# A decoder layer on one core: x transposed as it lands, its root applied behind the first products, the first weight halves in another order

## The chip, the cores and the metric

The kernel runs on one core of a Trainium2 chip. The metric is the device time of one launch in microseconds (us), lower is better.

The engines have queues of their own: TensorE (PE; its weight loads are PEld), VectorE (DVE), ScalarE (ACT), GpSimd (POOL), and SyncE (SP), which here only issues DMAs. They meet at semaphores: an instruction waits until a counter has reached a value, and each engine works strictly through its own list.

## The reference

```python
def rmsnorm(x, g):
    y = xf * lax.rsqrt(jnp.mean(xf * xf, axis=-1, keepdims=True) + EPS)
    return (y * g.astype(jnp.float32)).astype(x.dtype)
...
    h = rmsnorm(x, norm_mix[l])
    (c_q, c_kv, k_r, sg_u, sg_v, cb, cc, ch, ga, gb, gc) = split_cols(h @ w_in[l], IN_SIZES)
    y_a = mla_branch(c_q, c_kv, k_r, cos, sin, ...) @ w_a_out[l]
    y_b = spatial_gating_branch(sg_u, sg_v, sg_norm[l], w_s[l], b_s[l]) @ w_b_out[l]
    y_c = short_conv_branch(cb, cc, ch, conv_w[l]) @ w_c_out[l]
    merged = jax.nn.sigmoid(ga) * y_a + jax.nn.sigmoid(gb) * y_b + jax.nn.sigmoid(gc) * y_c
    x = x + merged @ w_o[l]
    h = rmsnorm(x, norm_ffn[l])
    x = x + hier_moe(h, ...)
return rmsnorm(x, final_norm)
```

x is 256 tokens by 1024 channels in float32, one layer. `w_in` has 1024 rows. `mla_branch` normalizes `c_q` (384 columns) and `c_kv` (256) by their own means, multiplies them up to queries, keys and values, and attends over 8 heads. `spatial_gating_branch` is `gelu(u) * (w_s @ rmsnorm(gelu(v)) + b_s)`. `short_conv_branch` is `cb * conv3(cc * ch)`, a convolution over three tokens. `hier_moe` sends each token through two of 32 experts.

## The kernel before

The 256 tokens are two tiles of 128 (`T` = 2). All large products are made in three passes: each float32 operand is split into `hi` (rounded to the float32r format) and `lo` (the rest), and `three` (L1221) adds hi*hi, hi*lo and lo*hi into one PSUM bank. A weight comes in halves of up to 128 x 2048 values, numbered `n`. SyncE loads half n into `raw` (6 slots), ScalarE writes `w_hi` from it (`split_hi`, L554), VectorE writes `w_lo` = raw - hi (`split_lo`, L797), TensorE multiplies. `w_hi` and `w_lo` have 3 slots each, so `split_hi(n)` waits until half n-3 is used (`half_used`). The loops of ScalarE and VectorE over n split half n+2 (`AHEAD`), and other work is put in by hand at certain n, so the code's order is each engine's order.

The halves before are q, q, kv, kv (numbers 0 to 3, `H_CQ` = 0, `H_CKV` = 2), then `cb` 4 and 5, `cc` 6 and 7 (`H_CC`), the up-projections of q and kv 8 to 10, `ch` 11 and 12, the gating's v and u 13 to 16, the gates and output products from 17, `w_o` from 35, then the experts. q and kv are made by tokens (`by_token`: x stands, the weight streams 384 or 288 columns); `cb`, `cc` and `ch` by channels (`by_channel`: the weight stands, 256 tokens stream).

At the start x is loaded in two tiles (L426), ScalarE takes the sums of squares (`squares`, L557), VectorE the mean (`mean_square`, L807), GpSimd the power -1/2 (`root`, L498), VectorE one Newton step (`refine`, L815 to L817). VectorE scales tile 0 of x (L823), ScalarE tile 1 (L567), both into `xn`. TensorE transposes `xn` (L1344), VectorE multiplies by the gain (`h_f`, L830), ScalarE rounds that to `hT_hi` (L573), and VectorE subtracts (`hT_lo`, L838). GpSimd issues twelve small loads (L503) behind its first power. The rotary angles are a chain of small VectorE steps (L844 to L858), and ScalarE takes their sine (L606).

Behind `cb` TensorE transposes two small weights (L1356, L1358) and the normalized q and kv (`cn`, L1368, ten of them). VectorE copies the first out of PSUM as `taps` and `wsT` (L934, L935). The last two transposes of `cn` go into the bank in which the taps stand, so they wait for that copy.

`PAD` (L63) is an unused tile ahead of TensorE's operands which sets their addresses to whole kilobytes.

## Time and profile before

| | us |
|---|---|
| three runs | 558.82, 559.22, 560.92 |
| median | 559.22 |
| the profiled execution | 560.72 |
| its span (first to last instruction) | 559.0 |
| TensorE busy | 536.9 (96%) |
| VectorE busy | 420.7 (75%) |
| ScalarE busy | 348.7 (62%) |
| GpSimd busy | 29.4 (5%) |

What lies around the span is 560.72 - 559.0 = 1.7 us. A row of the timeline gives the start of an instruction and its duration, both in us; an engine may start the next one a little before the last has ended. `x4` says that several like ones were merged. A float32 product (not a transpose, and not in float32r) shows as two records. In square brackets stands how long the engine was idle before it, and what ended that.

### The profile page before, as it was taken

How to read it: one execution, taken by the hardware profiler on the slowest of the kernel's cores; microseconds unless marked ns; L12 is line 12 of the kernel's file. 1: busy time of each engine (PE TensorE's matmuls, PEld its weight loads, DVE VectorE, ACT ScalarE, POOL GpSimd, SP SyncE). 2: the span in 40 equal slices, each digit the busy share in tenths (PEclk: the TensorE clock that was granted, in tenths of full speed). 3: DMA queues.
4: the chain of work that ended last, by engine and by line, in shares of the span. 5: the costliest groups of instructions: out<-in, count | busy, mean ns of one | idle time of the engine just before them, and what ended most of it. 6: DMA issues, size and time to landing. Idle time of an engine off the chain costs nothing.

```text
span 559.0 us, 6839 instructions
## 1 busy us (share of the span) xinstructions
PE 536.9 (96%) x2743; PEld 457.9 (82%) x2743; DVE 420.7 (75%) x453; ACT 348.7 (62%) x370; POOL 29.4 (5%) x64
## 2 busy tenths in 40 slices
PE   2999999999999999999999999999999999999993
PEld 2999898888888888887888888888888888888881
DVE  3784467866556656678888978898889888888965
ACT  6553654864542535385687767777677777777743
POOL 5332000000000000012000000000000000000000
PEclk9999999999999999999999999999999999999997
DMA  8976564444444656473999987999979999799302
GB/s 295 378 243 202 199 224 150 151 151 150 151 150 151 222 158 221 153 303 134 348 336 381 361 312 294 383 365 372 340 287 351 370 382 358 251 361 375 142 0 78
DMA packets 35123, 143.02 MB, mean 256 GB/s; under 512 B 2872, under 2 KB 4976, under 8 KB 22672
## 3 DMA queue, kind: packets, MB, share of 16 engines
q1 hardware_dynamic: 34128, 141.30, 70.0%
q0 software_dynamic: 672, 1.24, 0.8%
q8 instruction: 23, 0.38, 0.3%
q14 instruction: 12, 0.10, 0.1%
q10 hardware_dynamic: 288, 0.00, 0.0%
HBM read 141.49 MB, written 1.05 MB: 255 GB/s over the span
## 4 chain that ended last, share of the span: by engine, by line
issue 53%; PE 42%; DMA 1%; ACT 1%; DVE 1%; POOL 1%; SPq 0%; POOLq 0%; DVEq 0%
PE ps L1221 37%; DMA raw<-in_w_in 1%; PE ps L1281 1%; PE ps L1303 1%; POOL sel L537 1%; PE ps L1392 1%; PE ps L1333 1%; ACT w_hi L554 1%; PE ps L1293 0%; PE ps L1326 0%; PE ps L1455 0%; PE ps L1311 0%; PE ps L1317 0%; DVE hT_lo L838 0%; PE ps L1368 0%
## 5 line engine op out<-in xcount | busy, mean ns | idle before, releaser
L797 DVE TENSOR_TENSOR w_lo<-raw,w_hi 128x2048 fp32r<-128x2048 f32 (+2 forms) x99 | 221.8, 2242 | 71.8 <-ACT w_hi L554 69.8
L554 ACT ACTIVATE w_hi<-raw 128x2048 fp32r<-128x2048 f32 (+2 forms) x99 | 185.4, 1877 | 90.5 <-PE ps L1221 89.5
L1221 PE MATMUL ps<-w_hi,xg_hi 128*128 128x512 f32 x192 | 77.0, 401 | 1.0 <-DVE xg_lo L1058 1.0
L1221 PE MATMUL ps<-w_hi,hT_hi 128*128 128x512 f32 (+2 forms) x192 | 74.8, 389 | 0.5 <-DVE hT_lo L838 0.5
L1221 PE MATMUL ps<-w_hi,xg_lo 128*128 128x512 f32 x192 | 75.2, 391 | 0.0
L1221 PE MATMUL ps<-w_lo,xg_hi 128*128 128x512 f32 x192 | 74.8, 390 | 0.0
L1221 PE MATMUL ps<-w_hi,hT_lo 128*128 128x512 f32 (+2 forms) x192 | 73.4, 382 | 0.0
L1221 PE MATMUL ps<-w_lo,hT_hi 128*128 128x512 f32 (+2 forms) x192 | 73.3, 382 | 0.0
L1221 PEld LDWEIGHTS ps<-w_hi,xg_hi 128*128 128x128 f32 x192 | 36.3, 189 | 8.2 <-issue 1.2
L1221 PEld LDWEIGHTS ps<-w_hi,xg_lo 128*128 128x128 f32 x192 | 36.0, 188 | 7.9
L1221 PEld LDWEIGHTS ps<-w_hi,hT_hi 128*128 128x128 f32 x192 | 36.9, 192 | 6.7 <-DVE hT_lo L838 0.9
L1221 PEld LDWEIGHTS ps<-w_hi,hT_lo 128*128 128x128 f32 x192 | 36.7, 191 | 6.4
L1221 PEld LDWEIGHTS ps<-w_lo,hT_hi 128*128 128x128 f32 x192 | 36.9, 192 | 5.9
L1221 PEld LDWEIGHTS ps<-w_lo,xg_hi 128*128 128x128 f32 x192 | 36.2, 188 | 6.6
L1221 PE MATMUL ps<-w_more,xg_hi 128*128 128x512 f32 x128 | 40.3, 396 | 0.0
L1221 PE MATMUL ps<-w_hi,hidT_hi 128*128 128x512 f32 x96 | 37.7, 392 | 0.0
L1221 PE MATMUL ps<-w_hi,hidT_lo 128*128 128x512 f32 x96 | 37.4, 390 | 0.0
L1221 PE MATMUL ps<-w_lo,hidT_hi 128*128 128x512 f32 x96 | 37.3, 389 | 0.0
L708 ACT ACTIVATE hidT_hi<-ps 128x256 fp32r<-128x256 f32 x32 | 12.4, 386 | 34.6 <-PE ps L1566 34.6
L797 DVE TENSOR_TENSOR w_more<-raw_more,w_more 128x2048 fp32r<-128x2048 f32 x12 | 27.5, 2292 | 4.6 <-ACT w_more L554 4.1
L797 DVE TENSOR_TENSOR w_lo<-raw_more,w_hi 128x2048 fp32r<-128x2048 f32 x12 | 27.5, 2292 | 3.2 <-ACT w_hi L554 2.7
L797 DVE TENSOR_TENSOR w_more<-raw,w_more 128x2048 fp32r<-128x2048 f32 x11 | 25.2, 2292 | 5.1 <-ACT w_more L554 5.1
(272 smaller groups left out, 905.7 us busy)
## 6 DMA issues: line engine op xcount, KB each, us to landing
raw<-in_w_gate_up SPq DMA_DIRECT2D x52, 1024.0 KB, 5.2
raw<-in_w_in SPq DMA_DIRECT2D x22, 1024.0 KB, 5.3
raw<-in_w_down SPq DMA_DIRECT2D x20, 1024.0 KB, 5.6
raw_more<-in_w_gate_up SPq DMA_DIRECT2D x12, 1024.0 KB, 4.9
raw_more<-in_w_down SPq DMA_DIRECT2D x12, 1024.0 KB, 5.9
raw<-in_w_o SPq DMA_DIRECT2D x4, 1024.0 KB, 5.0
raw<-in_w_c_out SPq DMA_DIRECT2D x2, 1024.0 KB, 4.9
raw<-in_w_b_out SPq DMA_DIRECT2D x2, 1024.0 KB, 4.7
```

What stands on the lines that cost most here:

```text
L537: pool.tensor_scalar(sel[:, t, P * g:P * g + P], slot_f[:], gt[:, 4, t, g:g + 1], None, ALU.is_equal)\
L554: act.activation(dst, src, ACT.Copy).then_inc(hi_ready, 1)
L708: act.activation(hidT_hi[:, e % 2, :, :], ps[:, e % 2, 0:DE].rearrange("p (a b) -> p a b", b=P), ACT.Copy).then_inc(hidThi_ready, 1)
L797: dve.tensor_tensor(dst, src, hi, ALU.subtract).then_inc(lo_ready, 1)
L1221: ins = pe.matmul(dst, a, b, start=first and i == 0, stop=last and i == 2, skip_group_check=True)
L1281: ins = pe.matmul(ps[:, 4, keys * h:keys * h + keys], qT[:, h0 + h, P * t:P * t + P], kT[:, h0 + h, 0:keys], start=True, stop=True)
L1303: ins = pe.matmul(ps[:, 7, VH * (h0 + h):VH * (h0 + h) + VH], pT[:, u % 2, h * (t + 1) + b, :], v_sb[:, b, h0 + h, :], start=b == 0, stop= ...
L1333: ins = pe.matmul(ps[:, 2 + t, 0:NR], x1T[:, k, P * t:P * t + P], w_rt[:, k, :], start=k == 0, stop=k == KD - 1)
L1392: ins = pe.transpose(ps[0:QK, 4 + 2 * i + h // 4, P * (h % 4):P * (h % 4) + P], src[:, t, h, :], ident[:])
```

## The change

- x is transposed raw, as each tile lands (`turn_x`). The gain is put in where the transposed block leaves PSUM: ScalarE writes `hT_hi` with the gain as its scale, in four pieces of 128 x 128 (`turned_x_hi`), and VectorE `hT_lo` = ps * gain - hi (`turned_x_lo`). `h_f` is gone, and the scaled `xn` too.
- The root of x is taken later. Each user of the unscaled products multiplies it in: `refine(1)` and `refine(2)` times r0 for q and kv (their mean squares are multiplied by r0 squared, `root_square`), the rotary key columns, both gelus by their scale, all tanh gates by `half_root`. The convolution is by channels, so it needs the root along tokens: VectorE copies r0 into `tile_rows`, TensorE multiplies that by the identity (two products), VectorE copies the row out (`root_row`), squares it (`mean_row`), and multiplies z by the square and the convolution's result by the root.
- The halves are now q, kv, q, kv (`H_CKV` = 1 and `H_CQ_SUMMED` = 3).
- Half 0 is loaded in two parts, one behind each tile of x, and split in two parts (`first_split_hi`, `first_split_lo`). `first_half` multiplies part by part and tile by tile.
- TensorE multiplies a tile of ones by itself: 8 times at the start, 4 times after the first turned block, twice before the first product (`keep_busy`). The tile of ones is written by VectorE into `v_sb`, which nothing uses yet.
- The gain is loaded from ScalarE's queue, not GpSimd's. GpSimd issues six of its twelve small loads (0.53 MB) right after its constants, and the other six after the first half has been used; its first power follows them. The squares of x stand on ScalarE behind `split_hi(3)`, the mean behind `split_lo(3)`, the refinement behind `split_lo(4)`.
- Two small tiles are added and `PAD` is 16 values shorter. `hT_hi` has the same address in both kernels (133120), and so has `xg_hi` (168960).

TensorE at its start. Before it waits for the scaled x (`xn0_ready`, `xn1_ready`) and goes over to the products:

```order
L1344 MATMUL ps<-ident,xn 128x128 [waits xn0_ready,consts_ready]
L1344 MATMUL ps<-ident,xn 128x128 x3
L1344 MATMUL ps<-ident,xn 128x128 [waits xn1_ready]
L1344 MATMUL ps<-ident,xn 128x128 x11
L1221 MATMUL ps<-w_hi,hT_hi 128x384 [waits lo_ready,hTlo_ready]
```

And in the changed kernel, where `v_sb` is the tile of ones, L1402 a transpose of raw x and L1281 a product:

```order
L1416 MATMUL ps<-v_sb 128x128 [waits dense_ready]
L1416 MATMUL ps<-v_sb 128x128 x7
L1402 MATMUL ps<-ident,xs 128x128 [waits x_in0,consts_ready]
L1402 MATMUL ps<-ident,xs 128x128 x3
L1416 MATMUL ps<-v_sb 128x128 x4
L1402 MATMUL ps<-ident,xs 128x128 [waits x_in1]
L1402 MATMUL ps<-ident,xs 128x128 x3
L1402 MATMUL ps<-ident,xs 128x128 [waits x_in0]
L1402 MATMUL ps<-ident,xs 128x128 x3
L1402 MATMUL ps<-ident,xs 128x128 [waits x_in1]
L1402 MATMUL ps<-ident,xs 128x128 x3
L1416 MATMUL ps<-v_sb 128x128 x2
```

The transposes now wait for the load itself, and 14 products of ones stand among them.

ScalarE from its start in the changed kernel (L584 is a turned piece of x, L589 a part of half 0, L568 a whole half, L571 a square):

```order
L584 ACTIVATE hT_hi<-ps,g_mix 128x128 x3
L589 ACTIVATE w_hi<-raw 128x768 [waits first_blocks_in]
L584 ACTIVATE hT_hi<-ps,g_mix 128x128 [waits h_turned]
L584 ACTIVATE hT_hi<-ps,g_mix 128x128 x3
L589 ACTIVATE w_hi<-raw 128x768 [waits raw_landed0]
L568 ACTIVATE w_hi<-raw 128x1152 [waits raw_landed1]
L584 ACTIVATE hT_hi<-ps,g_mix 128x128 [waits h_turned]
L584 ACTIVATE hT_hi<-ps,g_mix 128x128 x3
L584 ACTIVATE hT_hi<-ps,g_mix 128x128 [waits h_turned]
L584 ACTIVATE hT_hi<-ps,g_mix 128x128 x3
L568 ACTIVATE w_hi<-raw 128x1536 [waits raw_landed2]
L568 ACTIVATE w_hi<-raw 128x1152 [waits half_used,raw_landed3]
```

Turns 2 and 3 of x stand behind the kv half, and the squares, which were first before, behind all of this.

VectorE around the first `cb` half, before:

```order
L797 TENSOR_TENSOR w_lo<-raw,w_hi 128x1152 [waits hi_ready] x2
L807 TENSOR_SCALAR stat<-stat 128x2 [waits ssq_ready]
L797 TENSOR_TENSOR w_lo<-raw,w_hi 128x2048 [waits hi_ready]
L815 TENSOR_TENSOR stat<-stat 128x2 [waits ms_ready,root_ready]
L816 SCALAR_TENSOR_TENSOR stat<-stat 128x2 [waits dve_chain]
L817 SCALAR_TENSOR_TENSOR stat<-stat 128x2 [waits dve_chain]
L944 TENSOR_SCALAR cn<-ps,stat 128x384 [waits dve_chain]
```

And in the changed kernel (L832 is `split_lo`, L844 the mean square, L852 to L854 the refinement, `pr` holds `tile_rows`):

```order
L832 TENSOR_TENSOR w_lo<-raw,w_hi 128x1152 [waits hi_ready]
L844 TENSOR_SCALAR stat<-stat 128x2 [waits ssq_ready]
L832 TENSOR_TENSOR w_lo<-raw,w_hi 128x2048 [waits hi_ready]
L852 TENSOR_TENSOR stat<-stat 128x2 [waits ms_ready,root_ready]
L853 SCALAR_TENSOR_TENSOR stat<-stat 128x2 [waits dve_chain]
L854 SCALAR_TENSOR_TENSOR stat<-stat 128x2 [waits dve_chain]
L991 TENSOR_SCALAR half_root<-stat 128x2 [waits r0_ready]
L993 COPY pr<-stat 128x128 x2
L995 TENSOR_TENSOR root_square<-stat 128x2
L843 TENSOR_TENSOR stat<-stat,root_square 128x2 [waits ssq_ready,dve_chain]
L844 TENSOR_SCALAR stat<-stat 128x2 [waits dve_chain]
L832 TENSOR_TENSOR w_lo<-raw,w_hi 128x2048 [waits hi_ready]
```

The root of x now stands between the first split of `cb` and the mean square of q, and the second split of `cb` is behind both.

The diff, cut:

```diff
-PAD, PAD_MIX, PAD_E = 168, 96, 168
-H_CQ, H_CKV, H_CB, H_CC, H_QUP, H_KVUP, H_CH, H_SGV, H_SGU = 0, 2, 4, 6, 8, 10, 11, 13, 15
+PAD, PAD_MIX, PAD_E = 152, 96, 168
+H_CQ, H_CKV, H_CB, H_CC, H_QUP, H_KVUP, H_CH, H_SGV, H_SGU = 0, 1, 4, 6, 8, 10, 11, 13, 15
+H_CQ_SUMMED = H_CQ + 3
...
         # SyncE
             for t in range(T):
                 sp.dma_start(xs[:, t, :], x_d[:, t, :]).then_inc(x_in[t], 16)
-            for n in range(N_MIX):
+                sp.dma_start(half_view(raw, RAW, 0)[:, 2 * t:2 * t + 2, :], halves[0][0][:, 2 * t:2 * t + 2, :])\
+                    .then_inc(raw_landed[0] if t else first_blocks_in, 16)
+            for n in range(1, N_MIX):
...
         # GpSimd
-            root(0)
-            for dst, src in small:
+            for dst, src in small[0:6]:
                 pool.dma_start(dst, src).then_inc(small_in, 16)
...
+            pool.wait_ge(half_used, 1)
+            for dst, src in small[6:]:
+                pool.dma_start(dst, src).then_inc(small_in, 16)
+            root(0)
             root(1)
             root(2)
...
         # ScalarE
+            act.dma_start(g_mix[:], norm_mix[0].rearrange("(p k) -> p k", k=KD)).then_inc(mix_gain_in, 16)
+            act.wait_ge(dense_ready, 1)
+            act.activation(rmax[:, 0:1], dense[:, 0:1], ACT.Copy)
+            def turned_x_hi(b):
+                t, k0 = b % T, 4 * (b // T)
+                act.wait_ge(h_turned, b + 1)
+                for k in range(4):
+                    act.activation(hT_hi[:, k0 + k, P * t:P * t + P], ps[:, 4 + b, P * k:P * k + P], ACT.Copy,
+                                   scale=g_mix[:, k0 + k:k0 + k + 1]).then_inc(hThi_ready, 1)
...
         # VectorE
+            dve.memset(dense, 1.0).then_inc(dense_ready, 1)
             dve.wait_ge(mix_gain_in, 16)
+            turned_x_lo(0)
+            first_split_lo(0)
+            turned_x_lo(1)
+            first_split_lo(1)
             split_lo(1)
+            turned_x_lo(2)
+            turned_x_lo(3)
+            split_lo(2)
...
                 if n == H_CC:
                     dve.wait_ge(small_turned, 1)
+                    then(dve.tensor_copy(root_row, ps[:, 4, P:P + SEQ].unsqueeze(1)))
+                    dve.tensor_tensor(mean_row, root_row, root_row, ALU.mult)
                     dve.tensor_copy(taps[:], ps[:, 4, 0:ROWS]).then_inc(taps_ready, 1)
...
                          z_ready)
+                    then(dve.tensor_tensor(z, z, mean_row.to_broadcast([P, 4, SEQ]), ALU.mult))
...
+                    then(dve.tensor_tensor(bT_f[:], bT_f[:], root_row.to_broadcast([P, 4, SEQ]), ALU.mult))
                     dve.tensor_tensor(bT_f[:], bT_f[:], cb_sb[:], ALU.mult).then_inc(bTf_ready, 1)
...
         # TensorE
+            def keep_busy(times):
+                for _ in range(times):
+                    pe.matmul(ps[:, 3, 0:P], dense, dense, start=True, stop=True, skip_group_check=True)
+            pe.wait_ge(dense_ready, 1)
+            keep_busy(8)
             pe.wait_ge(consts_ready, 1)
+            turn_x(0)
+            keep_busy(4)
+            turn_x(1)
+            turn_x(2)
+            turn_x(3)
+            keep_busy(2)
+            first_half(0, 0)
+            first_half(0, 1)
+            first_half(1, 0)
+            first_half(1, 1).then_inc(half_used, 1)
+            by_token(H_CKV, 0, 2, hT_hi, hT_lo, True, False)
+            pe.wait_ge(hTlo_ready, 2 * T)
+            by_token(H_CQ + 2, 4, 0, hT_hi, hT_lo, False, True)
+            by_token(H_CKV + 2, 4, 2, hT_hi, hT_lo, False, True)
...
+            pe.wait_ge(rows_ready, 1)
+            for t in range(T):
+                pe.matmul(ps[:, 4, P + P * t:2 * P + P * t], tile_rows[:, t, :], ident[:], start=True, stop=True)
```

## Rows read from the trace of the kernel before

**Rows 1.** The page, busy time of each engine (us, share of span, instructions).
```profile
PE 536.9 (96%) x2743; PEld 457.9 (82%) x2743; DVE 420.7 (75%) x453; ACT 348.7 (62%) x370; POOL 29.4 (5%) x64
```

**Rows 2.** Waits of TensorE: us in total, times, longest.
```profile
PE ps L1344 <- DVE xn L823: 10.3, 1, 10.3
PE ps L1221 <- DVE xg_lo L1058: 1.0, 1, 1.0
```

**Rows 3.** Timeline, 0 to 20.2 us: start, duration, what, idle before.
```profile
5.29 1.06 ACT L557 ACTIVATE h_f<-xs 128x1024 f32<-128x1024 f32 x1 [2.29 <-DMA xs<-in_x]
...
6.59 1.06 ACT L557 ACTIVATE h_f<-xs 128x1024 f32<-128x1024 f32 x1 [0.16 <-DMA xs<-in_x]
...
8.03 0.71 POOL L498 TENSOR_TENSOR stat<-stat,neg_half 128x2 f32<-128x2 f32 x1 [4.24 <-DVE stat L807]
...
8.77 1.48 ACT L554 ACTIVATE w_hi<-raw 128x1536 fp32r<-128x1536 f32 x1 [1.03 <-DMA raw<-in_w_in]
...
10.26 3.91 PE L1344 MATMUL ps<-ident,xn 128*128 128x128 f32 x16 [10.26 <-DVE xn L823]
...
14.69 0.69 PE L1221 MATMUL ps<-w_hi,hT_hi 128*128 128x384 f32 x1 [0.52 <-DVE hT_lo L838]
...
15.18 0.52 PE L1221 MATMUL ps<-w_lo,hT_hi 128*128 128x384 f32 x1
...
15.50 0.52 PE L1221 MATMUL ps<-w_hi,hT_lo 128*128 128x384 f32 x1
...
19.87 0.34 PE L1221 MATMUL ps<-w_lo,hT_hi 128*128 128x384 f32 x1
...
20.04 0.34 PE L1221 MATMUL ps<-w_hi,hT_lo 128*128 128x384 f32 x1
```

**Rows 4.** Timeline of TensorE, start and end of `cb`, start of `cc`.
```profile
31.78 0.28 PE L1221 MATMUL ps<-hT_hi,w_hi 128*128 128x256 f32 x1
31.90 0.28 PE L1221 MATMUL ps<-hT_hi,w_lo 128*128 128x256 f32 x1
...
43.38 0.24 PE L1356 MATMUL ps<-ident,cw_raw 24*128 24x24 f32 x1
...
45.12 0.36 PE L1221 MATMUL ps<-hT_hi,w_hi 128*128 128x256 f32 x1
```

**Rows 5.** Timeline of ScalarE and VectorE in the expert stage.
```profile
254.87 1.14 ACT L703 ACTIVATE xg_hi<-ps,g_ffn 128x128 fp32r<-128x128 f32 x4 [0.15 <-PE ps L1498]
...
256.35 1.13 DVE L1058 SCALAR_TENSOR_TENSOR xg_lo<-ps,g_ffn,xg_hi 128x128 fp32r<-128x128 f32 x4
```

**Rows 6.** Groups by form, 0 to 120 us: busy us, mean ns, idle before.
```profile
L797 DVE TENSOR_TENSOR w_lo<-raw,w_hi 128x2048 fp32r<-128x2048 f32 x15 | 34.2, 2287 | 14.5 <-ACT w_hi L554 14.4
...
L554 ACT ACTIVATE w_hi<-raw 128x2048 fp32r<-128x2048 f32 x15 | 28.7, 1914 | 24.4 <-PE ps L1221 24.4
...
L554 ACT ACTIVATE w_hi<-raw 128x1152 fp32r<-128x1152 f32 x2 | 2.3, 1158 | 4.0 <-PE ps L1221 4.0
...
L554 ACT ACTIVATE w_hi<-raw 128x768 fp32r<-128x768 f32 x1 | 0.8, 847 | 1.6 <-PE ps L1221 1.6
```

**Rows 7.** Timeline of VectorE: angles, mean square of q, taps.
```profile
18.91 0.25 DVE L844 CAST pos_f<-pos_i 128x2 f32<-128x2 int32 x1
...
21.75 2.62 DVE L797 TENSOR_TENSOR w_lo<-raw,w_hi 128x1152 fp32r<-128x1152 f32 x2
28.56 0.17 DVE L807 TENSOR_SCALAR stat<-stat 128x2 f32<-128x2 f32 x1 [4.19 <-ACT xn L557]
...
44.24 0.18 DVE L934 COPY taps<-ps 128x24 f32<-128x24 f32 x1 [2.06 <-PE ps L1358]
```

**Rows 8.** Timeline of GpSimd, the power for q.
```profile
28.82 2.69 POOL L498 TENSOR_TENSOR stat<-stat,neg_half 128x2 f32<-128x2 f32 x1 [9.03 <-DVE stat L807]
```

**Rows 9.** Timeline of VectorE, convolution and first scores.
```profile
97.40 1.23 DVE L996 TENSOR_TENSOR bT_f<-bT_f,cb_sb 128x1024 f32<-128x1024 f32 x1
...
103.47 0.17 DVE L871 TENSOR_SCALAR nmax<-rmax 128x2 f32<-128x2 f32 x1
```

**Rows 10.** The chain that ended last, at the second scores: start, us, what.
```profile
105.95 0.45 PE ps L1281 x4
```

More of the change, by code:

```diff
@@ L353, in trunk @@
             for j in range(2):
-                halves[h0 + j] = (win_d[:, 4 * j:4 * j + 4, c0:c0 + n], 4, n)
+                halves[h0 + (2 * j if h0 < H_CB else j)] = (win_d[:, 4 * j:4 * j + 4, c0:c0 + n], 4, n)
         halves[H_QUP] = (qup_d[:, 0:2, :], 2, HEADS * QK)
@@ L561, in _, with first_split_hi @@
                    .then_inc(pos_in, 16)
[L562 to L573 removed]
+            act.wait_ge(dense_ready, 1)
[6 more added lines that the diff above has]
+                                   scale=g_mix[:, k0 + k:k0 + k + 1]).then_inc(hThi_ready, 1)
+            def first_split_hi(j):
+                act.wait_ge(raw_landed[0] if j else first_blocks_in, 16)
+                act.activation(split_half(0)[0][:, 2 * j:2 * j + 2, :], raw_half(0)[:, 2 * j:2 * j + 2, :], ACT.Copy)\
+                    .then_inc(hi_ready if j else first_blocks_hi, 1)
+            act.wait_ge(mix_gain_in, 16)
+            turned_x_hi(0)
+            first_split_hi(0)
+            turned_x_hi(1)
+            first_split_hi(1)
+            split_hi(1)
+            turned_x_hi(2)
+            turned_x_hi(3)
             def attention_exp(u):
@@ L939, in _ @@
                     attention_scores(n - H_ATT - 1)
-                split_lo(n + AHEAD)
-                if n == H_CKV:
+                if n:
+                    split_lo(n + AHEAD)
+                if n == 1:
+                    mean_square(0, D)
+                if n == 2:
+                    r0 = refine(0, r0_ready)
+                    dve.tensor_scalar(half_root[:], r0, 0.5, None, ALU.mult).then_inc(half_root_ready, 1)
+                    for t in range(T):
+                        ins = dve.tensor_copy(tile_rows[:, t, :], r0[:, t:t + 1].to_broadcast([P, P]))
+                    ins.then_inc(rows_ready, 1)
+                    then(dve.tensor_tensor(root_square[:], r0, r0, ALU.mult))
+                if n == H_CQ_SUMMED:
                     r = refine(1)
+                    then(dve.tensor_tensor(r, r, r0, ALU.mult))
                     for t in range(T):
@@ L1356, in _ @@
             pe.transpose(ps[:, 4, 0:ROWS], cw_raw[:], ident[0:ROWS, 0:ROWS])
+            pe.wait_ge(rows_ready, 1)
+            for t in range(T):
+                pe.matmul(ps[:, 4, P + P * t:2 * P + P * t], tile_rows[:, t, :], ident[:], start=True, stop=True)
             for g in range(SGG):
```

115 lines of the change are left out of this document (61 added, 54 removed).

## The prediction

> **What bounds the kernel now.** I read the busy table first: TensorE is busy for 536.9 of 559.0 us, so work moved on any other engine is worth nothing unless TensorE waits for it [rows 1]. The waits view says where it waits: once, for 10.3 us, for the scaled input [rows 2]. The timeline of the first 20 us shows what lies behind this: ScalarE squares the two tiles of x at 5.29 and 6.59, GpSimd takes the power at 8.03, VectorE and ScalarE scale x, TensorE transposes from 10.26, and the first product stands at 14.69 [rows 3]. So the root is in series with everything, and x itself is there 5 us before TensorE touches it. The same rows show the second loss. Products of 384 columns start 0.32 us apart at 15.18 and 15.50 (384 / 0.32 = 1.2 columns per ns, the 1.2 GHz level) and 0.17 apart at 19.87 and 20.04, the 2.4 GHz level. TensorE had multiplied from 14.69 and only transposed before. Some 15 products ran at the low level where 28 would have fitted: 5.0 us that hold 2.6 us of work, a loss of 2.4. From 14.69 to 43.38 TensorE runs without a wait (q, kv, and the conv gate `cb`), and the next stage, `cc`, starts at 45.12 after 15 transposes [rows 4]. After that the waits view has nothing over 1.0 us [rows 2], so a start of `cc` that comes earlier by some time should move the end by that time. I forecast that start.
>
> **The change part by part.** The root leaves the path. TensorE transposes raw x as soon as it lands, and four pieces per turn are scaled by the gain and split on the way out of PSUM. The nearest rows are the same operations in the expert stage: four such ScalarE pieces in 1.14 us (one every 0.26), four on VectorE in 1.13 [rows 5]. A 4-block turn took about 0.9 us at the low level (16 in 3.91 with a 0.4 wait), and 0.47 at the high (15 in 1.74) [rows 3, 4].
>
> Landing. In the trace x's tiles are there at 5.3 and 6.6, and the first weight half (0.79 MB) at 8.77, so 0.36 MB per us [rows 3]. In the new order half of that weight block is between the tiles: x0 5.3, blocks 0-1 at 6.4, x1 at 7.7, blocks 2-3 at 8.8. The kv half (0.59 MB) would be at 10.4. Six small loads (0.53 MB) now leave GpSimd at about 3.8 and not 8.7, so they share the queues with these. Their price lies between 0 and 0.53 / 0.36 = 1.5 us; I take 0.9, since they are issued one by one until 7.7, so kv is at 11.3.
>
> ScalarE then (w_hi pieces: 768 in 0.85, 1152 in 1.16, 2048 in 1.92, each letting the next start 0.1 before its end [rows 6]): if the clock is low, x turn 0 is scaled 6.3 to 7.3, blocks 0-1 to 8.1, x turn 1 after the four multiplications of ones (8 records of 0.22) 9.0 to 10.0, blocks 2-3 to 10.8, kv 11.3 to 12.4, turns 2 and 3 to 14.5, q's second half (1.4) to 15.9, kv's second to 16.9. Then the squares of x, now here, 2.5 (the rows at 5.29 and 6.59 are 1.3 apart), a table load 1.3 and the sine 0.3, to 21.0, and the first `cb` half to 22.9. VectorE follows: turn 3's rest at 15.5, q's second half (about 1.7, between the 1.3 of 1152 in the pair at 21.75 and the 2.29 of 2048 [rows 6, 7]) at 17.6, the angle chain, which took 18.91 to 21.75 [rows 7], at 20.5, kv's second 1.3 at 21.8, the `cb` half at 25.2.
>
> TensorE by its own work needs 28.7 us from the first product to the end of `cb`, of which 2.4 was the low clock: 26.3. Both `cb` halves are 96 products 0.12 apart [rows 4], 11.7 us, so q and kv are 14.6. If the clock is at its high level by the first product, blocks 0-1 run from 9.5, blocks 2-3 wait for VectorE until 11.6, the second q half for 17.6, and q and kv are done at 25.0. `cb` starts with VectorE's 25.2, against 31.78, and ends at 36.9. Had nothing else been added, that is a gain of 6.4 us.
>
> Then the root comes back in. VectorE refines it after the first `cb` half: three steps, the half, two broadcast copies and the square, about 1.4 us, to 26.6. GpSimd's power is not late: its queue is held by the new wait on the first half (about 14 to 15.5), six load issues of 0.5 to 0.9 follow, 19.5, and the mean square is at 22.0; the power then takes 0.71, or until the VectorE split ends (row at 28.82: 2.69) [rows 3, 8], at the latest 25.8 and mostly under the split. From the mean square of q VectorE needed 28.56 to about 42.2, the idle 2.06 before the taps row at 44.24 [rows 7]: 13.6 us with four splits of 2048. One split is now ahead of it (less 2.2) and four small steps are added (0.8): 12.2. That ends at 38.8. The row of roots, its square and the taps must then leave PSUM, 1.0 us, so the taps are free at 39.8. TensorE, at 36.9, has the 2 products of the root row (4 records, 0.45, as the four at 105.95 [rows 10]) and 13 transposes before it needs the taps: 39.0. So it waits 0.8 us, two transposes follow, and `cc` starts at 40.1 against 45.12. **The gain is 5.0 us.**
>
> The rest I cost at nothing, by its cover. The two products of 128x1024 by a row (root and root squared, 1.2 us each, as the row at 97.40) fall on VectorE where it is nearly full. The first goes into 3 us of idle time. The second puts off the row maxima at 103.47 + 0.17 to 104.9, and TensorE asks for them at 105.95 [rows 9, 10], so 1.1 us is left; with this cover gone it would cost 1.2 once. The other factors are scale operands of activations that stand already. Six loads after the first half are needed at 37, some 12 us after they land. `PAD` is 64 bytes less for two tiles added, so every operand of TensorE lies where it did: nothing. Keeping both ends: the head costs from -0.6 to +1.0 around this (small loads, handoffs), the taps wait 0 to 1.2. Where the first shrinks the second grows, since VectorE's chain sets both: gains of 4.2 to 5.6.
>
> The clock is the open term. The eight multiplications of ones (16 records, 0.22 each at the low level, 3.5 us) run from about 1.2 to 4.7, then follow 0.6 idle, transposes, four more, transposes, two more. The trace of before shows that 4 us of transposes with a gap did not lift the clock: it rose 5.0 us into real products [rows 3]. Whether 3.5 us of ones does it, no row shows. The Trainium skill, "TensorE: Matmul & The Clock Gate", Part 4, says that the full clock does not engage for transposes; the trace agrees as far as it goes, by the rise at 19.7. By that rule the transposes in between keep nothing up, and if the ones fail the case below holds, with 556.4 in place of 554.2.
>
> **The rivals.** (a) *The ones do not lift the clock.* For it: the rows just named, and the first ones stop before x lands. Against it: they fill 3.5 us, in which the array does nothing but multiply, and 5.0 us of dense products lifted it here, after a stretch of transposes. Then all 16 transposes and the ones run at the low level, the first product stands at 11.5, TensorE has no waits, and 26.3 + 2.4 later `cb` ends at 40.2. The taps wait is gone. With 2.2 for transposes and root row `cc` starts at 42.4, a gain of 2.8: 556.4.
> (b) *The root returns later than I think.* GpSimd's power is locked out or its load issues take longer, and VectorE stands in its queue at the refinement with three splits behind it. TensorE has the next `cb` half until about 31 and then waits. Against it: 2.5 us of slack at the mean square, and the issues in the trace kept their 0.5 us beside VectorE's work. A delay of 3 us would be paid in full: a gain of 2, 557.2.
> (c) *Slower.* The clock rises, falls or stays low through the pieces: blocks 0-1, a wait, blocks 2-3, a wait, q's second half, a wait. Each us of work at the low level costs half of it. With the first product at 11.5 and all of q and kv at half rate (29.2 us for 14.6) `cb` starts at 40.7, and `cc` at 40.7 + 11.7 + 2.2 = 54.6, 9.5 later than before: 568.7. The change is a loss from the point where the low level costs more than 45.1 - (11.5 + 26.3 + 2.2) = 5.1 us, 10.2 us spent at it, twice the 5.0 of before. Against it: without waits between them the products lifted the clock in 5.0 us, and at the low level there are no waits.
> (d) *It gives more.* The small loads cost nothing and the taps don't wait: 6 us, 553.2.
>
> **How the numbers follow.** The profiled run took 560.72 us with a span of 559.0; less 5.0 is 555.7. The median of the three runs is 559.22, 1.5 below the profiled one, so the same gain is 554.2 there. Chances: forecast 0.55, (a) 0.22, (b) 0.10, (c) 0.05, (d) 0.08. The range takes in (a) and most of (b) at the top, the better end of the forecast and (d) at the bottom: 552.8 to 557.2. A measurement of this kernel can tell about 0.5% from none, 2.8 us. (a) lies right at this bound and is split. Faster is the forecast, (d) and half of (a), 0.74 (a little taken off for the runs' own spread of 2 us: 0.73); within the bound the other half of (a) and (b), 0.21; slower 0.06.
>
> **What would show it.** In the new profile: the first product before 10 with 384 columns 0.17 apart (the clock), `cb` starting at 25 (head), `cc` at 40 (root). If TensorE waits for `pT` or the taps for about 0.8 us, the chain on VectorE is right; if it doesn't and `cc` is at 42, the clock is. A row of the power on GpSimd that ends after 26 would show (b). Any wait at the attention scores at about 100 would show that the two row products weren't covered. It is wrong altogether if stages past `cc` don't keep the lead, by a wait that is nowhere in the trace of before.

## The result, and the profile after

| | before | after |
|---|---|---|
| median of the timed runs, us | 560.72 (7 runs, 558.77 to 561.76) | 556.46 (7 runs, 556.05 to 557.95) |
| the profiled execution | 560.72 | 556.46 |
| its span | 559.0 | 554.6 |
| start of `cc` in it | 45.12 | 40.72 |

The ratio of the means (556.68 to 560.16) is 0.9938, with a 95% interval of 0.9918 to 0.9958: 0.6% faster. The medians alone would give 0.9924, since four of the seven runs of before fell in the upper of the two groups described below. The forecast was 554.2 in a range of 552.8 to 557.2, so the sign and the range hold and the middle is 2.3 us too low. The change brought forward the start of `cc` by 45.12 - 40.72 = 4.4 us in the profiled pair; 5.0 was forecast.

One thing has to be known for all that follows. The runs of before lie in two groups with nothing between them. Of the 46 taken beside the experiments 22 lie at 558.83 to 559.24 and 24 at 560.2 to 561.06. The median of the first three, 559.22, was in the lower group; the profiled execution, 560.72, in the upper one.

The waits of TensorE in the kernel after (us in total, times, longest) answer [rows 2]:

```profile
PE ps L1402 <- DMA xs<-in_x: 1.8, 1, 1.8
PE ps L1416 <- DVE v_sb L875: 1.1, 1, 1.1
PE ps L1281 <- DVE xg_lo L1118: 1.0, 1, 1.0
```

The 10.3 us for the scaled input are gone. TensorE waits 1.1 for the tile of ones and 1.8 for the second tile of x. The timeline of TensorE's start (start, duration, what, idle before) answers [rows 3]:

```profile
1.12 3.78 PE L1416 MATMUL ps<-v_sb 128*128 128x128 f32 x16 [1.12 <-DVE v_sb L875]
4.69 0.78 PE L1402 MATMUL ps<-ident,xs 128*128 128x128 f32 x4
5.31 1.06 PE L1416 MATMUL ps<-v_sb 128*128 128x128 f32 x8
8.19 2.70 PE L1402 MATMUL ps<-ident,xs 128*128 128x128 f32 x12 [1.82 <-DMA xs<-in_x]
10.68 1.06 PE L1416 MATMUL ps<-v_sb 128*128 128x128 f32 x4
11.39 0.64 PE L1281 MATMUL ps<-w_hi,hT_hi 128*128 128x384 f32 x1
11.86 0.36 PE L1281 MATMUL ps<-w_lo,hT_hi 128*128 128x384 f32 x1
```

The ones do lift the clock: the first 16 records take 3.78 us, 0.24 each, and the 8 behind the first turned block 1.06, 0.13 each. Then it falls again, as the windows show (stretch and length in us; busy time and count of PE, PEld, DVE, ACT, POOL; granted clock; share and GB/s of the DMA):

```profile
7.00:8.00 1.00, 0.00 (x0) 0.00 (x0) 1.00 (x5) 0.55 (x1) 0.82 (x4) 1.00 0.87 301
8.00:9.00 1.00, 0.81 (x5) 0.81 (x6) 0.82 (x1) 0.00 (x0) 0.05 (x2) 0.73 1.11 419
9.00:10.00 1.00, 1.00 (x6) 1.00 (x5) 0.00 (x0) 0.78 (x4) 0.00 (x0) 0.50 1.06 384
...
12.00:13.00 1.00, 1.00 (x8) 1.00 (x7) 0.38 (x1) 0.51 (x1) 0.00 (x0) 1.00 1.06 399
```

TensorE was idle from about 6.4 to 8.19. Just behind that wait, at about 8.5 (the 0.73 is the mean of its window), the granted clock went from 1.00 (2.4 GHz) to 0.50 (1.2 GHz), and it stayed there until about 11.9. Most of the transposes and the first product ran at the low level, which is why the product stands at 11.39 and not at the forecast 9.5.

ScalarE and VectorE after, the steps of the forecast:

```profile
12.49 1.17 ACT L568 ACTIVATE w_hi<-raw 128x1152 fp32r<-128x1152 f32 x1 [1.40 <-DMA raw<-in_w_in]
13.56 2.15 ACT L584 ACTIVATE hT_hi<-ps,g_mix 128x128 fp32r<-128x128 f32 x8
```

```profile
23.73 2.29 DVE L832 TENSOR_TENSOR w_lo<-raw,w_hi 128x2048 fp32r<-128x2048 f32 x1 [0.79 <-ACT w_hi L568]
...
39.42 0.42 DVE L977 COPY pT<-ps 128x256 f32<-128x256 f32 x1
39.88 0.43 DVE L978 TENSOR_TENSOR pT<-pT 128x256 f32<-128x256 f32 x1
40.22 0.18 DVE L979 COPY taps<-ps 128x24 f32<-128x24 f32 x1
...
99.71 0.17 DVE L914 TENSOR_SCALAR nmax<-rmax 128x2 f32<-128x2 f32 x1
```

The kv half lands at 12.49, 1.2 later than the 11.3 of the forecast, and what hangs on it is late too, by 0.8 and then 0.6: `w_lo` of the first `cb` half is ready at 23.73 + 2.29 = 26.0, not 25.2, and the taps are free at 40.4, not 39.8.

The timeline of TensorE at the end of `cb` answers [rows 4]:

```profile
38.07 0.24 PE L1439 MATMUL ps<-ident,cw_raw 24*128 24x24 f32 x1
...
39.22 1.74 PE L1454 MATMUL ps<-ident,cn 128*128 128x128 f32 x10
40.72 0.36 PE L1281 MATMUL ps<-hT_hi,w_hi 128*128 128x256 f32 x1
```

And the chain that ended last (start, us, what), around the same place:

```profile
11.74 26.40 PE ps L1281 x192
...
39.42 0.43 DVE pT L977
39.88 0.43 DVE pT L978
40.30 0.10 DVE taps L979
40.41 0.04 issue
40.45 0.51 PE ps L1454 x2
```

TensorE multiplies through from 11.39 to 38.07. Then VectorE's three steps on the row of roots and the taps are on the path: they hold the last two transposes, though only for about 0.4 us (in the kernel with the taps copied first, below, the same stretch from 38.07 to `cc` is that much shorter).

The measure that the experiments share is what is left behind the start of `cc`: 560.72 - 45.12 = 515.6 before, 556.46 - 40.72 = 515.7 after. No stage past it gave anything back.

### The profile page after: what moved, and what is told of

Its sections match the earlier page's. It is cut to its first block, busy times and chain, and to the rows that moved or that the text cites. A ratio compares the mean times of both kernels' runs of the same rounds, so it can differ in the third digit from the quotient of the medians.

```text
span 554.6 us, 6946 instructions
## 1 busy us (share of the span) xinstructions
PE 540.2 (97%) x2775; PEld 461.6 (83%) x2775; DVE 423.6 (76%) x474; ACT 350.8 (63%) x383; POOL 27.1 (5%) x63
## 4 chain that ended last, share of the span: by engine, by line
issue 54%; PE 43%; DMA 1%; DVE 1%; POOL 1%; SPq 0%; POOLq 0%; DVEq 0%
PE ps L1281 37%; DMA xs<-in_x 1%; PE ps L1341 1%; PE ps L1363 1%; POOL sel L551 1%; PE ps L1478 1%; PE ps L1393 1%; PE ps L1402 0%; PE ps L1353 0%; PE ps L1386 0%; PE ps L1541 0%; PE ps L1371 0%; PE ps L1377 0%; PE ps L1416 0%; POOLq L103 0%
## 5 line engine op out<-in xcount | busy, mean ns | idle before, releaser
L832 DVE TENSOR_TENSOR w_lo<-raw,w_hi 128x2048 fp32r<-128x2048 f32 (+2 forms) x98 | 220.1, 2248 | 72.0 <-ACT w_hi L568 70.2
L568 ACT ACTIVATE w_hi<-raw 128x2048 fp32r<-128x2048 f32 (+2 forms) x98 | 183.6, 1882 | 83.3 <-PE ps L1281 81.9
L1281 PE MATMUL ps<-w_hi,xg_hi 128*128 128x512 f32 x192 | 77.0, 401 | 1.0 <-DVE xg_lo L1118 1.0
L1281 PE MATMUL ps<-w_hi,xg_lo 128*128 128x512 f32 x192 | 75.1, 391 | 0.0
L1281 PE MATMUL ps<-w_lo,xg_hi 128*128 128x512 f32 x192 | 74.8, 390 | 0.0
L1281 PE MATMUL ps<-w_hi,hT_hi 128*128 128x512 f32 (+2 forms) x192 | 74.0, 386 | 0.0
L1281 PE MATMUL ps<-w_hi,hT_lo 128*128 128x512 f32 (+2 forms) x192 | 72.5, 378 | 0.0
L1281 PE MATMUL ps<-w_lo,hT_hi 128*128 128x512 f32 (+2 forms) x192 | 72.4, 377 | 0.0
L1281 PEld LDWEIGHTS ps<-w_hi,xg_hi 128*128 128x128 f32 x192 | 36.3, 189 | 8.2 <-issue 1.2
L1281 PEld LDWEIGHTS ps<-w_hi,xg_lo 128*128 128x128 f32 x192 | 36.0, 188 | 7.8
L1281 PEld LDWEIGHTS ps<-w_lo,xg_hi 128*128 128x128 f32 x192 | 36.1, 188 | 6.7
L1281 PEld LDWEIGHTS ps<-w_hi,hT_lo 128*128 128x128 f32 x192 | 36.0, 188 | 6.4
L1281 PEld LDWEIGHTS ps<-w_lo,hT_hi 128*128 128x128 f32 x192 | 36.3, 189 | 5.8
L1281 PEld LDWEIGHTS ps<-w_hi,hT_hi 128*128 128x128 f32 x192 | 36.2, 189 | 5.8
L1281 PE MATMUL ps<-w_more,xg_hi 128*128 128x512 f32 x128 | 40.3, 396 | 0.0
L1281 PE MATMUL ps<-w_hi,hidT_hi 128*128 128x512 f32 x96 | 37.7, 392 | 0.0
L1281 PE MATMUL ps<-w_hi,hidT_lo 128*128 128x512 f32 x96 | 37.4, 390 | 0.0
L1281 PE MATMUL ps<-w_lo,hidT_hi 128*128 128x512 f32 x96 | 37.3, 389 | 0.0
L743 ACT ACTIVATE hidT_hi<-ps 128x256 fp32r<-128x256 f32 x32 | 12.4, 386 | 34.5 <-PE ps L1652 34.5
L832 DVE TENSOR_TENSOR w_more<-raw_more,w_more 128x2048 fp32r<-128x2048 f32 x12 | 27.5, 2292 | 4.5 <-ACT w_more L568 4.0
L832 DVE TENSOR_TENSOR w_lo<-raw_more,w_hi 128x2048 fp32r<-128x2048 f32 x12 | 27.5, 2291 | 3.2 <-ACT w_hi L568 2.7
L832 DVE TENSOR_TENSOR w_more<-raw,w_more 128x2048 fp32r<-128x2048 f32 x11 | 25.2, 2292 | 5.1 <-ACT w_more L568 5.1
```

Source lines behind the costliest of these rows:

```text
L568: act.activation(dst, src, ACT.Copy).then_inc(hi_ready, 1)
L743: act.activation(hidT_hi[:, e % 2, :, :], ps[:, e % 2, 0:DE].rearrange("p (a b) -> p a b", b=P), ACT.Copy).then_inc(hidThi_ready, 1)
L832: dve.tensor_tensor(dst, src, hi, ALU.subtract).then_inc(lo_ready, 1)
L1281: ins = pe.matmul(dst, a, b, start=first and i == 0, stop=last and i == 2, skip_group_check=True)
```

## The experiments

Two theories stood. By one the head sets the gain (what lands when, VectorE's splits, the taps), and the rest of the gap to the forecast is the profiled run of before, whose clock was low for its first 5 us of products. By the other the clock's fall after the wait for x is what was lost. "Start of `cc`" below is always that of the profiled run, "rest" its time less that start.

**Before, looked at once more.** Nothing is changed.

> The kernel before, unchanged, in one more look. Its runs so far lie in two groups, near 558.9 and near 560.7 us, and the profiled one took 560.72, with the clock rising at 19.7 us, 5.0 us into the products. Theory: the groups differ by how long TensorE runs at the low level at the start (or at another place). If this look is in the lower group, the clock rises about 3.4 us earlier, near 16.3, and cc starts near 43.4 in place of 45.12, 1.7 us less. If it is in the upper group, the record is as before. Rival: the groups differ at the end or around the span; then the start looks the same in both.

It took 558.85 us, in the lower group. Its timeline at the first products:

```profile
14.80 0.44 PE L1221 MATMUL ps<-w_hi,hT_hi 128*128 128x384 f32 x1 [0.52 <-DVE hT_lo L838]
15.08 0.34 PE L1221 MATMUL ps<-w_lo,hT_hi 128*128 128x384 f32 x1
...
41.48 0.24 PE L1356 MATMUL ps<-ident,cw_raw 24*128 24x24 f32 x1
...
43.22 0.36 PE L1221 MATMUL ps<-hT_hi,w_hi 128*128 128x256 f32 x1
```

The second product starts 0.28 after the first and those behind it are 0.17 to 0.18 apart, against 0.32 until 19.7 in [rows 3]. `cb` ends 26.7 us after the first product (41.48), against 28.7, and `cc` starts at 43.22: 1.90 before the other run, of the 1.87 by which the two times differ. The rest is 515.6 in both. So one kernel has two starts, and its two groups are this far apart. The level is read from the spacing here, and has to be. The windows of both profiles give a granted clock of 1.00 from 0 to 22 us, and the mean granted clock of both is 0.994, though 5 us at half rate would take 0.004 off one of them. The reason is that the clock's record in a trace begins with its first rise. That is at 19.7 us in the one and at 14.8 us in the other, which agrees with the spacing. That every run of the upper group had the low clock is inferred from these two profiles.

**Before, with ones.** TensorE multiplies ones from 1.1 to 10.

```diff
+            dve.memset(dense, 1.0).then_inc(dense_ready, 1)
             mean_square(0, D)
...
+            pe.wait_ge(dense_ready, 1)
+            keep_busy(29)
             pe.wait_ge(consts_ready, 1)
```

> The kernel before, with 29 multiplications of ones from the start until the scaled x is there (about 10 us), and nothing else changed. Theory: the clock is at its high level at the first product, which loses no 2.4 us to the low level, and the transposes take half as long: the first product stands at 14.3, cb ends at 40.6, cc starts at 42.4 against 45.12, 2.7 us faster than before. What the changed kernel has beyond that, 1.7 us, is the root off the path. Rival: ones do not raise the clock for what follows, and cc starts at 45 as before.

559.12 us (12 runs) against 558.96 (17 of before): ratio 0.9995, 0.9983 to 1.0007. The clock was high at the first product and `cc` started at 43.34, as in the lower group. The profiled run took 559.93 though, and its rest is 516.6, one more. The windows show it, in the router's stage:

```profile
247.00:248.00 1.00, 1.00 (x11) 1.00 (x11) 0.28 (x2) 1.00 (x2) 0.00 (x0) 0.97 1.02 418
248.00:249.00 1.00, 1.00 (x4) 0.81 (x4) 0.76 (x5) 1.00 (x1) 0.00 (x0) 0.50 0.96 401
...
250.00:251.00 1.00, 1.00 (x6) 0.83 (x4) 0.00 (x0) 0.07 (x1) 0.00 (x0) 0.50 0.93 393
```

TensorE had just been busy throughout, and the clock stood at 0.50 through the windows from 248 to 251. The expected 42.4 was missed by 0.9. The last twelve of the 16 transposes took only 1.58 us, but then TensorE waited 1.8 for VectorE's `hT_lo`, and the first product stood at 14.93, where 14.3 was expected and 14.69 was the old value. So the high clock under the transposes gained nothing. The start with ones is worth nothing against the lower group either; that they make it the usual one is likely from the 12 times, but only one run was profiled. Another stretch can take about 1 us, with no cause found: it did in 3 of the 13 profiles of this study (rests of 516.6 to 517.0, where the other ten have 515.6 to 515.8).

**After, without ones.** All three `keep_busy` calls are gone.

```diff
             pe.wait_ge(dense_ready, 1)
-            keep_busy(8)
             pe.wait_ge(consts_ready, 1)
             turn_x(0)
-            keep_busy(4)
             turn_x(1)
...
-            keep_busy(2)
             first_half(0, 0)
```

> The changed kernel without its 14 multiplications of ones. Theory: the ones at the start raise the clock, it falls again while TensorE waits for the second tile of x (1.8 us), and the two last ones keep TensorE multiplying up to the first product, so that the clock rises at 11.9. Without them the first product stands about 0.7 us earlier (10.7), some 5 us of products run at the low level, cb ends at about 39.4 and cc starts at about 41.8 against 40.7: about 1.0 us slower than the changed kernel. Rival: the ones are worth nothing, since the clock fell before the second tile came; then the first product is 0.7 us earlier at the same clock, and cc starts at 40.4 or before.

556.56 us (6 runs), ratio 0.9947, 0.9928 to 0.9966: the same as with them. `cc` starts at 40.62, with them at 40.72. The chain that ended last no longer begins with TensorE:

```profile
2.69 9.69 DMA raw<-in_w_in
...
12.40 1.18 ACT w_hi L568
...
14.96 2.07 DVE hT_lo L863 x8
17.04 1.77 DVE w_lo L832
...
18.94 19.10 PE ps L1281 x144
```

The kv half lands at 12.4, and the splits behind it give the second q half to TensorE at 18.94, which waits 0.3 for it. In this kernel the two bounds lie on each other: TensorE at the low level and VectorE's chain both end `cb` at 38.0 to 38.1. What ones can save is hidden by VectorE.

**After, all small loads behind the first half.**

```diff
-            for dst, src in small[0:6]:
-                pool.dma_start(dst, src).then_inc(small_in, 16)
             then(pool.memset(mask[:], 1.0))
...
             pool.wait_ge(half_used, 1)
-            for dst, src in small[6:]:
+            for dst, src in small:
                 pool.dma_start(dst, src).then_inc(small_in, 16)
```

> The changed kernel with all twelve small loads issued after the first half is used. Theory: six of them share the DMA engines with x's second tile and the first kv half, which landed at 8.14 and 12.49. Without them the tile lands at 7.3 or before and kv at about 11, TensorE waits at most 1.0 us for the tile and has cb ready 0.8 us or more sooner, and cc starts at about 40.0, since VectorE's chain moves with the kv half: 0.6 us faster. Rival: the landing is set by the order of x and the weight blocks alone; then both land as before and nothing moves. GpSimd's first power may come 0.6 later, behind twelve issues.

555.43 us (6 runs), ratio 0.9927, 0.9908 to 0.9946. ScalarE:

```profile
10.85 1.17 ACT L566 ACTIVATE w_hi<-raw 128x1152 fp32r<-128x1152 f32 x1 [0.16 <-DMA raw<-in_w_in]
```

The kv half is there by 10.85, and not at 12.49: the six loads (0.53 MB) cost 1.6 us, just past the upper end of what I had given them (0 to 1.5), where I took 0.9. The clock stayed high in this run, so TensorE followed: first product 9.86, `cb` ends at 36.58, 1.5 earlier. The second tile of x came hardly sooner, though (transposes at 8.07, not the 7.3 expected). `cc` starts at 39.75, only 1.0 earlier, because TensorE now waits 0.7 for the taps:

```profile
PE ps L1452 <- DVE taps L977: 0.7, 1, 0.7
```

GpSimd's first power, behind twelve issues, stands at 22.60 beside VectorE's split and takes 2.50 us instead of 0.72:

```profile
22.60 2.50 POOL L509 TENSOR_TENSOR stat<-stat,neg_half 128x2 f32<-128x2 f32 x1
```

**After, the taps copied before the square.**

```diff
-                    then(dve.tensor_copy(root_row, ps[:, 4, P:P + SEQ].unsqueeze(1)))
+                    dve.tensor_copy(root_row, ps[:, 4, P:P + SEQ].unsqueeze(1))
+                    then(dve.tensor_copy(taps[:], ps[:, 4, 0:ROWS]), taps_ready)
                     dve.tensor_tensor(mean_row, root_row, root_row, ALU.mult)
-                    dve.tensor_copy(taps[:], ps[:, 4, 0:ROWS]).then_inc(taps_ready, 1)
```

> The changed kernel with the copy of the taps ahead of the square of the root row on VectorE. Theory: TensorE waits there for 0.4 to 0.5 us (ten transposes take 1.5 us in place of 1.08), because VectorE's chain from the first cb split to the taps is late. With the taps 0.4 us earlier cc starts 0.3 to 0.4 us earlier, at 40.3 to 40.4. Rival: the transposes are held by something else, the normalized kv; then the start of cc stays at 40.7.

555.73 us (6 runs, 555.62 to 555.87), ratio 0.9928, 0.9911 to 0.9944. The chain at that place holds no step of VectorE:

```profile
38.98 1.17 PE ps L1454 x10
40.14 19.88 PE ps L1281 x141
```

From the end of `cb` to `cc` it is 39.90 - 37.66 = 2.24 us, against 2.65 after: the taps cost 0.4. The other 0.4 of the earlier `cc` is that the clock was high at the first product here (9.66). So with VectorE's chain unchanged the low clock of the profiled run of after cost 0.4, not the 1.7 by which its first product was late. The kernel without the row products, below, is the same as after up to `cc` and had the high clock too; there the same difference is only 0.24 (`cc` at 40.48).

**After, with the old order of the halves** (q, q, kv, kv).

```diff
-H_CQ, H_CKV, H_CB, ... = 0, 1, 4, ...
+H_CQ, H_CKV, H_CB, ... = 0, 2, 4, ...
...
-            by_token(H_CKV, 0, 2, hT_hi, hT_lo, True, False)
             pe.wait_ge(hTlo_ready, 2 * T)
-            by_token(H_CQ + 2, 4, 0, hT_hi, hT_lo, False, True)
-            by_token(H_CKV + 2, 4, 2, hT_hi, hT_lo, False, True)
+            by_token(H_CQ + 1, 4, 0, hT_hi, hT_lo, False, True)
+            by_token(H_CKV, 0, 2, hT_hi, hT_lo, True, False)
+            by_token(H_CKV + 1, 4, 2, hT_hi, hT_lo, False, True)
```

> The changed kernel with the halves in the old order q, q, kv, kv. Theory: q's second half is a third larger (0.79 MB against 0.59) and needs the last two turned blocks of x, which VectorE writes last. It would land 0.5 us later than kv did (about 13.0), and TensorE waits after its first half (15.9) for VectorE until about 17.4 or 18.0 in place of running kv: cb ends 1 to 2 us later, and cc starts 0.5 to 1.5 us later than 40.7. Rival: VectorE's chain up to the second q half ends at the same time in both orders (18.9), so TensorE only waits at another place and cc stays within 0.3.

561.52 us (10 runs), ratio 1.0035, 1.0018 to 1.0051: slower than before, and 5.1 slower than after. That is more than I had expected. The profile accounts for 4.1 of the 5.1 (`cc` at 44.83 against 40.72); its run, 560.52, is one of the two fastest, and eight of the ten runs have a lower mean granted clock, 0.988 or less, so the remaining 1.0 is probably more time at the low level. TensorE's longest wait, and the windows around it (columns as above):

```profile
PE ps L1281 <- DVE hT_lo L863: 4.0, 1, 4.0
```

```profile
16.00:18.00 2.00, 0.00 (x0) 0.00 (x0) 2.00 (x8) 2.00 (x6) 2.00 (x4) 1.00 1.05 407
18.00:20.00 2.00, 1.36 (x4) 1.36 (x5) 1.97 (x6) 2.00 (x4) 0.91 (x2) 0.52 1.06 406
20.00:22.00 2.00, 2.00 (x9) 2.00 (x9) 1.73 (x10) 1.98 (x3) 0.00 (x0) 0.62 1.11 245
```

With the kv half gone from the place where turned blocks 2 and 3 are still on their way, TensorE stands for 4.0 us (the kv half is 3.2 of work, 15.88 to 19.06 in the kernel after), and in this wait the clock falls to 0.50 (the granted clock, the last figure but two: 0.52 and 0.62 in the second and third row) and comes back only at about 21.4, which costs half of the 2.8 us of products in between. `cc` starts at 44.83. This is rival (c), the slower one, in part: the clock's share is the 1.4 us, and the rest is the wait for VectorE, which that rival did not price. Whether the new order would help the kernel before was not tried.

**After, without the products by the row of roots.** The two multiplications of z and of the convolution's result by the root are left out, which leaves out a part of the computation.

```diff
-                    then(dve.tensor_tensor(z, z, mean_row.to_broadcast([P, 4, SEQ]), ALU.mult))
...
-                    then(dve.tensor_tensor(bT_f[:], bT_f[:], root_row.to_broadcast([P, 4, SEQ]), ALU.mult))
```

> The changed kernel without the two products of 128x1024 by the root row and its square (so the convolution branch lacks its root). Theory: both lie under other work, so leaving them out (2.4 us of VectorE) gives nothing: the second scores and the experts start as in the changed kernel, within 0.2 us. Rival: VectorE is full there (4.9 of 5 us busy before the change), and TensorE waits for the row maxima; then up to 1.2 us come back.

556.9 us (7 runs), ratio 0.9946, 0.993 to 0.9963. Not a gain: 2.5 us of VectorE's work taken away change nothing. The row maxima are ready 0.46 us earlier counted from the start of `cc` (99.01 - 40.48 = 58.53, against 99.71 - 40.72 = 58.99), and nobody asks for them that soon. Its profiled run has the low stretch in the router's stage (rest 516.8).

**After, both tiles of x ahead of the weight.**

```diff
             for t in range(T):
                 sp.dma_start(xs[:, t, :], x_d[:, t, :]).then_inc(x_in[t], 16)
+            for t in range(T):
                 sp.dma_start(half_view(raw, RAW, 0)[:, 2 * t:2 * t + 2, :], halves[0][0][:, 2 * t:2 * t + 2, :])\
```

> The changed kernel with both tiles of x loaded ahead of the two parts of the first half. Theory: the second tile lands at about 6.6 as before the change, and TensorE's wait for it (1.8 us) is gone, but cc still starts at 40.5 to 40.7, since VectorE's chain from the kv half's landing (about 12.4) does not move. Rival: the second tile sets the start; then the first product and cc come up to 1.5 us earlier.

556.68 us (4 runs), ratio 0.9934, 0.9912 to 0.9956: no change. The wait has moved, not gone. Its waits and timeline:

```profile
PE ps L1282 <- DVE w_lo L873: 1.8, 1, 1.8
```

```profile
6.32 1.59 PE L1403 MATMUL ps<-ident,xs 128*128 128x128 f32 x12
...
10.17 0.45 PE L1282 MATMUL ps<-w_hi,hT_hi 128*128 128x384 f32 x1 [1.81 <-DVE w_lo L873]
```

The transposes are done by 7.9, the two last ones by 8.4, and then TensorE waits 1.8 for the first part of the weight. The first product comes 1.2 earlier than in the profile of after, whose transposes ran at the low level, but 0.3 to 0.5 later than in the profiles of the same head with a high clock (9.66 to 9.86). And the clock falls after it (0.32 apart from 11.5 to 14.7), and `cb` ends at 38.35.

**The combination.** Loads behind the first half, the first power between the two groups of six, and the taps first.

```diff
             pool.wait_ge(half_used, 1)
-            for dst, src in small[6:]:
+            for dst, src in small[0:6]:
                 pool.dma_start(dst, src).then_inc(small_in, 16)
             root(0)
+            for dst, src in small[6:]:
+                pool.dma_start(dst, src).then_inc(small_in, 16)
             root(1)
```

> The changed kernel with both single edits together: all small loads after the first half is used (GpSimd's first power between the two sixes), and the taps copied ahead of the square of the root row. Theory: VectorE's chain, which starts with the landing of the first kv half, is the bound of the start of cc in both, so the two gains add: 0.9 and 0.8 us in the profiles, cc at about 39.0, and a time 1 us or a little more under the changed kernel. Rival: TensorE's own work becomes the bound after the first of them, since it ended cb at 36.6 with late loads and needs 2.2 us up to cc: then 38.9 to 39.2 is also the floor.

554.62 us (5 runs, 554.19 to 555.96), ratio 0.9905, 0.9888 to 0.9922. `cb` ends at 36.75, `cc` starts at 38.99 with no wait for the taps, and TensorE is the only bound:

```profile
11.44 25.38 PE ps L1281 x186
```

Its profiled run took 555.96, with a rest of 517.0. The windows have the low stretch again:

```profile
244.00:246.00 2.00, 2.00 (x5) 1.53 (x6) 1.62 (x10) 0.91 (x2) 0.00 (x0) 0.50 1.02 422
```

With the usual rest of 515.7 it would be 38.99 + 515.7 = 554.7, which is what the median shows.

**The combination without ones, and with x first.** The edits are those shown above, on top of the combination.

> The kernel with late small loads and the taps first, without any ones. Theory: in the changed kernel the ones brought nothing since VectorE's chain stood over TensorE; here TensorE is the bound, so the clock counts. The two last ones leave the path (0.45 us earlier), but the transposes and some products run at the low level, 1 to 2 us more: cb ends 0.5 to 1.5 us later than 36.75 where the clock is late, and the time is 0.5 us or more above that with ones. Rival: the clock is high early in half of the runs without any ones, as in the kernel before; then the medians are equal.

> The kernel with late small loads and the taps first, and x's two tiles loaded first. There TensorE ran without a wait from x's second tile (8.2) to cb's end (36.75), so the tile is the bound. With it at 6.6 the transposes end by 8.4, and the first product is bound by the first weight part on VectorE at about 9.5: cb ends 0.3 to 0.8 us earlier, at 36.0 to 36.4, and cc follows by at most as much, 38.3 to 38.7. Rival: the first weight part lands 1.3 us later and gives it all back: no change or a loss up to 0.5.

Without ones: 556.26 us (6 runs, 555.86 to 556.41), ratio 0.9929, 0.9912 to 0.9946. `cc` at 40.53, 1.54 later than with them. The products start at 10.51 at the low level and stay there until 13.5:

```profile
10.51 0.67 PE L1281 MATMUL ps<-w_hi,hT_hi 128*128 128x384 f32 x1
...
12.57 0.52 PE L1281 MATMUL ps<-w_hi,hT_hi 128*128 128x384 f32 x1
```

So once VectorE's chain is no longer in the way, the ones are worth 1.6 us, where they were worth nothing in the kernel as changed. With x first: 555.2 us (6 runs, 554.52 to 556.21), ratio 0.9909, 0.9891 to 0.9928. I had hoped for a gain, and there is none. The first product stands at 10.10, no earlier than the combination's 10.04; in its profiled run the clock falls behind the wait for the weight as in the run without the combination, and `cc` is at 40.52.

## Why the prediction was right, and where it was wrong

**The bound, right.** A start of `cc` that comes earlier moves the end by as much. The rest is 515.6 to 515.8 in ten of thirteen profiles with `cc` anywhere from 39 to 45, and each of the three others has one stretch of low clock at about 245 us.

**The sum against the profiled run: 5.0, measured 4.3.** 560.72 - 5.0 = 555.7 was forecast for an execution like the profiled one, and 556.46 came. `cc` stood 0.6 later than forecast (40.72 for 40.1), and that is nearly all of it.

**The step that failed: "TensorE by its own work needs 28.7 us ... of which 2.4 was the low clock", and "the same gain is 554.2 there".** The sum counts the end of a low clock as part of the gain, some 2 us of the 5.0, and then takes all 5.0 from a median that was 1.5 below the profiled run. But 1.5 below was the group in which there was no low clock to lose. In the second profile of before `cc` stands at 43.22; against it the forecast `cc` of 40.1 would have been worth 3.1, and 559.2 - 3.1 = 556.1. The measured `cc` makes it 43.22 - 40.72 = 2.5, and 559.2 - 2.5 = 556.7. So of the 2.3 us by which 554.2 is off, 556.1 - 554.2 = 1.9 is this step. The term itself was too large as well: at the high level TensorE needs 26.7 us from the first product to the end of `cb` (14.80 to 41.48), where the sum had 26.3, so the low clock took 2.0 and not 2.4. The gap between the profiled time and the other runs was on the page, and I had named it without asking which term of my own sum it was. The Trainium skill, "TensorE: Matmul & The Clock Gate", Part 1, says that one kernel can have a different number of its first products at the low level from run to run. The trace agrees: some 15 in one profile of before, none in the other. The rule of the Trainium skill that I did weigh, from Part 4 of the same page, that transposes don't bring the full clock, isn't borne out by the second profile, where only transposes ran ahead of a first product at the high level.

**The small loads, mis-sized.** Taken at 0.9, between 0 and 1.5. They cost 1.6 in the landing of the kv half, 1.0 at the start of `cc`, and 1.0 in time (556.46 against 555.43). The part taken too low is about the 0.6 by which `cc` was late.

**The clock, rival (a): half right.** The ones do lift the clock, as the forecast had it, so the rival fell as put. But in the profiled run it fell again behind the wait for x, and the first product stood at 11.4, the 11.5 of the rival. The other profiles with the same start of TensorE (loads late, taps first, no rows, the combination) had it at 9.7 to 10.0 and at the high level. The price was a different one: 0.2 to 0.4 and not 2.3, because TensorE's late start used up time that it would have waited for VectorE. The rival's sum, first product plus TensorE's own work, was the right one (11.39 + 26.7 = 38.1), but it had 2.4 us of low clock behind the first product, where the clock was back after about 0.5.

**The root's return, right.** The forecast had all steps of the root behind the first `cb` split end at 26.6, after 1.4 us; they ended at 27.0, after 1.0, since the split itself was 0.8 late. The taps were free at 40.4 (39.8), and they were on the path: 0.4 after, 0.7 with the loads late, 0.8 forecast. Rival (b) has no row: GpSimd's first power ran at 23.03 in 0.72, and VectorE wanted it at 25.94.

**The two products in the convolution, right.** Their cover held: the maxima are ready 0.5 later, where 1.2 was forecast, and nothing waits.

**The order of the halves, not costed.** I gave q, kv, q, kv no term of its own. It is the largest single part of the change that was taken out: without it the rest of the change loses 0.35% instead of gaining 0.62%. The forecast's timeline had it inside (blocks 2 and 3 late, the second q half at 17.6, kv's 3.2 us between), but it never said what would stand there otherwise, and its rival (c), at 0.05, was put at the clock where it depends on this order.

**What stays open.** Why the clock comes up in one run and not in another, and what makes it fall in the router's stage, was not settled. That the upper group of before is the low clock in each run rests on one profile of each group. The timed runs add one fact here. The mean granted clock is 0.993 or 0.994 in 45 of the 46 runs of before, but 0.991 in four of the seven of after, as in the profiled one, whose clock fell once more. So falls after the first rise seem to come more often in the changed kernel, which would eat a part of the gain. And the runs don't separate how much of the gain in the median is the clock being lost less often: against the lower group of before the change is worth 558.85 - 556.46 = 2.4 us, against the upper 4.3.

## What to carry to other kernels

If the profiled run and the timed runs differ by more than the runs of a group do, find out which term of the sum the difference is, and don't take a gain from a median in which it can't be: one more profile of the old kernel would have moved this forecast by 1.9 us. When a long wait is removed from an engine, ask what fills the places where the next short waits come up; here the order of two weight halves was worth more than all else. And a measure against a slow start (the ones) can be worth nothing until the other engine's chain is shorter than the start: here its worth went from 0 to 1.6 us with two small edits elsewhere.
